# The filter network on two partition halves, and modulation steps placed behind the first filter units

## The edit

The inputs of the network get a semaphore of their own (`s_net`), `cond` another, and the load of `w3` moves ahead of the inputs that the network doesn't use. For part s the network works on 512 columns of 128 partitions: the first 512 positions on partitions 0 to 63, the other 512 on partitions 64 to 127. The last sines write both halves back to partitions 0 to 63, and the split into `hs` is made in three pieces. The sums of `w3` and the low half `W2` move from VectorE to GpSimd, and the clearing of the upper `W2` to ScalarE. The first three modulation steps, on TensorE and VectorE, move from among the network's layers to behind unit 0 (one), unit 1 (one) and the first `close` (two in place of one on TensorE). Three loads of `w_ada` move behind the loads of later windows.

```diff
...
-        w1, w2 = ph.sb("w1", [33, 64]), ph.sb("w2", [64, 128])
+        w1, w2 = ph.sb("w1", [33, 64]), ph.sb("w2", [128, 64])
...
+        s_net, s_cond, s_wz = ph.sem("net_landed"), ph.sem("cond_landed"), ph.sem("w_low_cleared")
...
                 sp.dma_start(g["Ks" if q else "Kp"][o, par * (MT if q else 1) + f, at], spec[:, n % 2, :]).then_inc(s_st[n % 2], 16)
 
             ada = Ada(ada_load)
-            sp.dma_start(z, a["z"]).then_inc(s_in, 16)
-            sp.dma_start(w1[:], a["filt_w1"]).then_inc(s_in, 16)
+            sp.dma_start(z, a["z"]).then_inc(s_net, 16)
+            sp.dma_start(w1[:], a["filt_w1"]).then_inc(s_net, 16)
             for x in range(2):
-                sp.dma_start(w2[:, 64 * x:64 * x + 64], a["filt_w2"]).then_inc(s_in, 16)
-                sp.dma_start(fb[64 * x:64 * x + 64, :], a["filt_b"]).then_inc(s_in, 16)
-            for dst, name in ((cond, "cond"), (bada, "bada"), (g["gains"], "gains"), (g["ident"], "ident"), (sel, "sel"), (sgn_f, "sgn")):
+                sp.dma_start(fb[64 * x:64 * x + 64, :], a["filt_b"]).then_inc(s_net, 16)
+            for x in range(2):
+                sp.dma_start(w2[64 * x:64 * x + 64, :], a["filt_w2"]).then_inc(s_net, 16)
+            sp.dma_start(cond[:], a["cond"]).then_inc(s_cond, 16)
+            for x in range(2):
+                sp.dma_start(w3[64 * x:64 * x + 64].rearrange("p d o f -> p (d o f)"), a["filt_w3"]).then_inc(s_w3, 16)
+            for dst, name in ((bada, "bada"), (g["gains"], "gains"), (g["ident"], "ident"), (sel, "sel"), (sgn_f, "sgn")):
                 sp.dma_start(dst[:], a[name]).then_inc(s_in, 16)
             for x, s in enumerate("ps"):
                 sp.dma_start(wmid[:, x, :], a[f"wmid_{s}"]).then_inc(s_in, 16)
                 sp.dma_start(rowf[:, x, :], a[f"rowf_{s}"]).then_inc(s_in, 16)
-            for x in range(2):
-                sp.dma_start(w3[64 * x:64 * x + 64].rearrange("p d o f -> p (d o f)"), a["filt_w3"]).then_inc(s_w3, 16)
             ada()
             win_load(0)
             basis_load(0)
...
             basis_load(1)
             ada()
             basis_load(2)
-            ada(3)
-            sp.wait_ge(s_sin, 4)
+            sp.wait_ge(s_sin, 6)
             for o in range(2):
                 sp.dma_start(skip[:, o, :], a["hyena_bias"][o:o + 1, :].to_broadcast([128, DH])).then_inc(s_skip, 16)
-            for n in range(2, PER):
+            for n in range(2, PER - 1):
                 win_load(n)
-                if n < PER - 1:
-                    ada()
+                ada()
+            ada()
             basis_load(3)
+            ada()
+            win_load(PER - 1)
+            ada()
             for o in range(2):
                 if o:
                     basis_load(NCO + 3)
...
 
             ada = Ada(ada_step)
 
-            def hidden(layer, blocks):
-                for b in blocks:
-                    c0, c1 = BLK[b]
+            def hidden_p(layer):
+                if layer:
+                    pe.wait_ge(s_sin, 1)
+                pe.matmul(pf[0][0:64, 0:ZS - ZP], w2[0:64] if layer else w1[:], (hid[0:64] if layer else z)[:, ZP:ZS],
+                          start=True, stop=True).then_inc(s_h, 1)
+
+            def hidden_s(layer):
+
+                for h in range(2):
+                    rows, out = slice(64 * h, 64 * h + 64), pf[1 + layer][64 * h:64 * h + 64, :]
                     if layer:
-                        pe.wait_ge(s_sin, 1 if b == 0 else 2)
-                    pe.matmul(pf[b][0:128 if layer else 64, 0:c1 - c0], (w2 if layer else w1)[:],
-                              (hid[0:64] if layer else z)[:, c0:c1], start=True, stop=True).then_inc(s_h, 1)
+                        pe.wait_ge(s_sin, 2)
+                        mm = pe.matmul(out, w2[rows], hid[rows, ZS:ZS + 512], start=True, stop=True)
+                    else:
+                        mm = pe.matmul(out, w1[:], z[:, ZS + 512 * h:ZS + 512 * h + 512], start=True, stop=True)
+                mm.then_inc(s_h, 1)
 
             def gen(n):
                 o, t = UNITS[n]
                 if n == 0:
-                    pe.wait_ge(s_wl, 2)
-                pe.wait_ge(s_hl, 1 if t < 0 else 2)
+                    pe.wait_ge(s_wl, 1)
+                    pe.wait_ge(s_wz, 1)
+                pe.wait_ge(s_hl, 1 if t < 0 else 3)
                 for s in range(2):
                     if n:
                         pe.wait_ge(s_AB, 2 * (n - 1) + s + 1)
...
                     mm = pe.matmul(pk[n % 2][:], sgn[ones_at(gi), :], mid_l[ones_at(gi), s, :], start=False, stop=True)
                 mm.then_inc(s_k, 1)
 
-            pe.wait_ge(s_in, 16 * 16)
-            hidden(0, (0, 1, 2))
-            ada(2)
-            hidden(1, (0,))
-            hidden(1, (1, 2))
+            pe.wait_ge(s_net, 16 * 6)
+            hidden_p(0)
+            hidden_s(0)
+            hidden_p(1)
+            hidden_s(1)
+            pe.wait_ge(s_in, 16 * 9)
+            gen(0)
             ada()
-            gen(0)
             gen(1)
+            ada()
             sums(0)
             middles()
             close(0)
-            ada()
+            ada(2)
             gen(2)
             sums(1)
             ada()
...
 
         @block.scalar
         def _(act):
-            act.wait_ge(s_in, 16 * 16)
-            act.activation(sgn[:], sgn_f[:], ACT.Copy)
+            act.wait_ge(s_cond, 16)
             act.activation(sc[:], cond[:], ACT.Silu).then_inc(s_silu, 1)
-            for layer in range(2):
-                for b, (c0, c1) in enumerate(((ZP, ZS), (ZS, ZN))):
-                    act.wait_ge(s_y, 2 * layer + b + 1)
-                    part = hid[0:128 if layer else 64, c0:c1]
-                    act.activation(part, y[0:128 if layer else 64, c0:c1], ACT.Sin).then_inc(s_sin, 1)
-                    if layer:
-                        act.wait_ge(s_sin, 3 + b)
-                        act.activation(hs[:, c0:c1], part, ACT.Copy).then_inc(s_hh, 1)
-                if layer == 0:
-                    act.wait_ge(s_ws, 2)
-                    act.activation(W1[:], wsum, ACT.Copy).then_inc(s_wh, 1)
+            for part, (rows, c0, c1) in enumerate(((64, ZP, ZS), (128, ZS, ZS + 512))):
+                act.wait_ge(s_y, part + 1)
+                act.activation(hid[0:rows, c0:c1], y[0:rows, c0:c1], ACT.Sin).then_inc(s_sin, 1)
+            act.wait_ge(s_ws, 2)
+            act.activation(W1[:], wsum, ACT.Copy).then_inc(s_wh, 1)
+            act.activation(W2[64:128], wsum[64:128], ACT.Copy, scale=0.0).then_inc(s_wz, 1)
+            act.wait_ge(s_y, 3)
+            act.wait_ge(s_h, 3)
+            act.activation(hid[0:64, ZP:ZS], y[0:64, ZP:ZS], ACT.Sin).then_inc(s_sin, 1)
+            act.wait_ge(s_sin, 3)
+            act.activation(hs[0:64, ZP:ZS], hid[0:64, ZP:ZS], ACT.Copy).then_inc(s_hh, 1)
+            act.wait_ge(s_y, 4)
+            act.wait_ge(s_h, 4)
+            for h in range(2):
+                c0 = ZS + 512 * h
+                act.activation(hid[0:64, c0:c0 + 512], y[64 * h:64 * h + 64, ZS:ZS + 512], ACT.Sin).then_inc(s_sin, 1)
+            for h in range(2):
+                c0 = ZS + 512 * h
+                act.wait_ge(s_sin, 4 + h)
+                act.activation(hs[0:64, c0:c0 + 512], hid[0:64, c0:c0 + 512], ACT.Copy).then_inc(s_hh, 1)
+            act.wait_ge(s_in, 16 * 9)
+            act.activation(sgn[:], sgn_f[:], ACT.Copy).then_inc(s_sin, 1)
 
             def absolute(n):
                 for s, out in enumerate((MA, MB[:])):
...
                         act.wait_ge(s_sum, n)
                         act.wait_ge(s_MA, n)
                     else:
-                        act.wait_ge(s_hl, 2)
+                        act.wait_ge(s_hl, 3)
                         act.wait_ge(s_AB, 2)
                     act.activation(out, AB[:, 2 * s:2 * s + 2, :], ACT.Abs).then_inc(s_abs, 1)
 
...
 
         @block.gpsimd
         def _(pool):
+            pool.wait_ge(s_w3, 32)
+            pool.tensor_tensor(wsum[:, :, 0, :], w3[:, 0], w3[:, 1], ALU.add).then_inc(s_ws, 1)
+            pool.tensor_tensor(wsum[:, :, 1, :], w3[:, 1], w3[:, 0], ALU.subtract).then_inc(s_ws, 1)
+            pool.wait_ge(s_wh, 1)
+            pool.tensor_tensor(W2[0:64], wsum[0:64], W1[0:64].bitcast(F32), ALU.subtract).then_inc(s_wl, 1)
             for n in range(len(UNITS)):
                 for s in range(2):
                     pool.wait_ge(s_AB, 2 * n + s + 1)
...
             ada = Ada(ada_out)
 
             def reduced(layer, part):
-                c0, c1 = ((ZP, ZS), (ZS, ZN))[part]
-                np_ = 128 if layer else 64
-                for b in ((0,) if part == 0 else (1, 2)):
-                    b0, b1 = BLK[b]
-                    dve.wait_ge(s_h, 3 * layer + b + 1)
-                    ins = dve.tensor_scalar(y[0:np_, b0:b1], pf[b][0:np_, 0:b1 - b0], fb[0:np_, layer:layer + 1],
-                                            fb[0:np_, 2:3], ALU.add, ALU.mult)
-                chain(ins)
```

(40 more changed lines are left out.)

## What the kernel has to compute

```python
def ada_mod(cond, w_ada, b_ada):
    m = jax.nn.silu(cond) @ w_ada + b_ada
    return jnp.split(m, N_MOD, axis=-1)

def implicit_filter_fft(length, w1, b1, w2, b2, w3, freq):
    ...
    z = jnp.concatenate([t, jnp.cos(bands * w), -jnp.sin(bands * w)], axis=-1)
    hid = jnp.sin(fr * (z @ w1.astype(f32) + b1.astype(f32)))
    hid = jnp.sin(fr * (hid @ w2.astype(f32) + b2.astype(f32)))
    filt = (hid @ w3.astype(f32)).reshape(length, 2, HYENA_ORDER, D_HYENA)
    ...
    filt = filt * window[:, None, None, :]
    fwd, bwd = filt[:, 0], filt[:, 1]
    two_sided = jnp.concatenate([fwd, jnp.zeros((1, HYENA_ORDER, D_HYENA), f32), bwd[1:][::-1]], axis=0)
    two_sided = two_sided / jnp.sum(jnp.abs(two_sided), axis=0, keepdims=True)
    return jnp.fft.rfft(two_sided, axis=0)
```

## Baseline

| | before |
|---|---|
| median of 3 runs (lowest, highest) | 3416.4 us (3412.28, 3417.86) |
| the profiled execution: its time, its span | 3407.46 us, 3405.7 us |
| TensorE busy over the span | 3194.1 us (94%) |
| from 0 to 10 us: TensorE, VectorE busy | 0.22 us, 2.05 us |
| from 10 to 50 us (sum of four stretches): TensorE, VectorE busy | 19.83 us, 31.10 us |
| from 60 to 80 us: TensorE, VectorE busy; granted clock | 8.25 us, 12.36 us; 0.57 |
| from 100 to 150 us: TensorE, VectorE busy; granted clock | 47.45 us, 32.85 us; 0.90 |

### Profiler output for the unedited kernel

The page is one execution under the profiler, slowest core; times in us unless marked ns, Lnnn a source line. Parts: engine busy times, 40 slices in busy tenths (PEclk is TensorE's granted clock), DMA queues, the critical chain, the costliest instruction groups (busy, mean ns, idle before and its releaser), DMA issues.

```text
span 3405.7 us, 54105 instructions
## 1 busy us (share of the span) xinstructions
PE 3194.1 (94%) x22270; PEld 2430.2 (71%) x22270; DVE 2196.7 (65%) x2820; ACT 1655.7 (49%) x2154; POOL 373.3 (11%) x316
## 2 busy tenths in 40 slices
PE   4898999979899894999999999999999999999996
PEld 2443788878778773777777777777777777777774
DVE  6643333167666547777777777777777777777775
ACT  1102322156412333666666666666666666666663
POOL 1210100011244131000000000000000000000010
PEclk8999999989999896999999999999999999999998
DMA  3465342254676434788778778777777777777785
GB/s 138 182 221 195 99 128 94 72 146 126 223 245 218 150 101 165 278 299 293 273 289 298 274 285 295 275 288 289 278 289 281 281 291 280 285 283 289 277 325 200
DMA packets 226034, 791.14 MB, mean 232 GB/s; under 512 B 28525, under 2 KB 35321, under 8 KB 221564
## 3 DMA queue, kind: packets, MB, share of 16 engines
q1 hardware_dynamic: 206028, 722.02, 57.3%
q0 software_dynamic: 19760, 65.65, 6.7%
HBM read 730.31 MB, written 57.26 MB: 231 GB/s over the span
## 4 chain that ended last, share of the span: by engine, by line
PE 58%; DMA 1%; DVE 1%; ACT 0%; issue 0%; POOL 0%; SPq 0%; ACTq 0%; POOLq 0%; DVEq 0%
PE exp_bank L2779 15%; PE exp_bank L2781 14%; PE exp_bank L2780 14%; PE exp_bank L2789 14%; PE exp_bank L2761 1%; DMA out_y<-exp_xb 1%; PE exp_bank L2763 1%; DMA exp_xb<-residual 0%; PE exp_bank L2747 0%; DVE g_pick L2342 0%; DVE g_pick L2341 0%; DVE g_pick L2344 0%; DVE exp_lo L2475 0%; DMA exp_xq<-hidden_rows,g_rows_q 0%; PE exp_bank L2751 0%
## 5 line engine op out<-in xcount | busy, mean ns | idle before, releaser
L2475 DVE TENSOR_TENSOR exp_lo<-exp_raw,exp_hi 128x1024 fp32r<-128x1024 f32 x1056 | 1277.4, 1223 | 249.4 <-ACT exp_hi L2471 191.0
L2471 ACT ACTIVATE exp_hi<-exp_raw 128x1024 fp32r<-128x1024 f32 x1056 | 1119.2, 1061 | 572.0 <-PE exp_bank L2781 558.4
L2779 PE MATMUL exp_bank<-exp_hi,exp_xt 128*128 128x512 f32 (+1 forms) x1536 | 588.6, 383 | 1.3 <-DVE exp_xt L2628 1.0
L2781 PE MATMUL exp_bank<-exp_hi,exp_xt 128*128 128x512 f32 (+1 forms) x1536 | 571.9, 372 | 0.0
L2780 PE MATMUL exp_bank<-exp_lo,exp_xt 128*128 128x512 f32 (+1 forms) x1536 | 571.4, 372 | 0.0
L2779 PEld LDWEIGHTS exp_bank<-exp_hi,exp_xt 128*128 128x128 f32 x1536 | 289.4, 188 | 86.9 <-issue 39.1
L2781 PEld LDWEIGHTS exp_bank<-exp_hi,exp_xt 128*128 128x128 f32 x1536 | 289.6, 189 | 52.0
L2789 PE MATMUL exp_bank<-exp_raw,exp_xtp 128*32 128x256 f32 (+1 forms) x6144 | 324.1, 363 | 0.0
L2780 PEld LDWEIGHTS exp_bank<-exp_lo,exp_xt 128*128 128x128 f32 x1536 | 290.2, 189 | 45.4
L2779 PE MATMUL exp_bank<-exp_hi,exp_hid 128*128 128x512 f32 x704 | 283.7, 403 | 10.4 <-DVE exp_lo L2475 10.4
L2781 PE MATMUL exp_bank<-exp_hi,exp_hid 128*128 128x512 f32 x704 | 275.8, 392 | 0.0
(11 more groups left out here) (407 smaller groups left out, 4294.0 us busy)
## 6 DMA issues: line engine op xcount, KB each, us to landing
exp_raw<-in_w SPq DMA_DIRECT2D x1056, 512.0 KB
hy_table<-in_basis_s POOLq DMA_DIRECT2D x64, 512.0 KB
carry_tiles<-in_w_ada SPq DMA_DIRECT2D x24, 1024.0 KB, 5.6
proj_raw<-in_w_in SPq DMA_DIRECT2D x24, 512.0 KB
filt_table<-in_kbasis_s SPq DMA_DIRECT2D x18, 512.0 KB, 6.3
spectrum_s<-filt_spec SPq DMA_DIRECT2D x34, 256.0 KB, 2.4
carry_flex<-spectrum_s SPq DMA_DIRECT2D x16, 512.0 KB
features<-proj_xr SPq DMA_DIRECT2D x12, 512.0 KB, 3.0
```

Of the source, the lines that this page charges most:

```text
L2471: act.activation(st.hi[:, n % st.ns, :], raw(n), ACT.Copy).then_inc(st.hi_done, 1)
L2475: dve.tensor_tensor(st.lo[:, n % st.ns, :], raw(n), st.hi[:, n % st.ns, :].bitcast(F32), ALU.subtract).then_inc(st.lo_done, 1)
L2779: pe.matmul(out, xh, wh, start=(k == 0), stop=False)
L2781: mm = pe.matmul(out, xl, wh, start=False, stop=(k == nk - 1))
```

## Timing with the edit

Run time went up by 2.0%.

| | before | after |
|---|---|---|
| median (lowest, highest) of 5 runs on the same chip | 3412.28 us (3411.45, 3417.86) | 3482.12 us (3479.53, 3482.58) |
| ratio after to before, 95% interval | | 1.0198 (1.0184 to 1.0212) |
| span of the profiled execution | 3405.7 us | 3477.7 us |
| TensorE busy | 3194.1 us | 3218.4 us |
| waits of `filt_pa` sums for `g_pick` | 7.2 us, 2 times | 64.7 us, 20 times |

A forecast was written before the change was run, and what follows sets the result against it. Before about 80 us one chain, inputs through two network layers to unit 0, was taken to bound the kernel. 20 us gained less 5.5 given back, less a little for later loads: 3416.4 - 14 = 3402 us, range 3395 to 3410.

The forecast's parts named there:

- one chain through the network to unit 0: Before about 80 us: landed inputs through two network layers bound the kernel; time lost at its head moves later phases forward.
- A start near 6 us: Head of the kernel: TensorE, with six input loads to wait for, starts near 6 us in place of 9.78 us.
- Unit 0 near 28 us, 20 us gained: End of the head: unit 0 starts near 28 us in place of 48.24 us, a gain of 20 us.
- the three reduction operations: Network layers: 3.72 us over 1,024 columns should halve on 512; with other operations, part s saves about 3.5 us, twice.
- GpSimd's own work: Head: the w3 sums need about 7 us on GpSimd and W2, 2,048 columns, another 7.
- forecast near 27: Head: GpSimd ends its sums and W2 near 27 us.
- The last piece of `hs`: End of the network: expected near 27 us, when GpSimd also ends.
- 5.4 us given back: Between units, two VectorE copies with adds cost 1.2 us; the second modulation step behind the first close costs about 4.2 us.
- The wait for a copy behind VectorE's reciprocal: Behind the first close: TensorE's second modulation step needs a copy VectorE makes only after its reciprocal of 3.36 us.
- Net: 20 - 5.5 = 14.5 us: Whole kernel: head gain less what is given back, less a little for later modulation loads.
- The way to a slower kernel that was named: GpSimd holds W2 far longer while late modulation weights and clock stall TensorE through transforms: some 3425 us; slower, chance 0.03.

## Looking back

### Why the prediction was wrong

The kernel became 2.0% slower where it had been predicted 0.4% faster. The cause of the measured outcome is that VectorE was left one modulation step behind TensorE. Behind the first close TensorE makes two modulation steps and VectorE one, so from there on TensorE's turning sums wait for a copy that VectorE makes only behind its next filter work: 64.7 us in 20 waits, all but 2.1 us of it behind the start of unit 2. With the one missing VectorE call put back, the changed kernel took 3399.55 us in place of 3482.12; with the same call taken out of the kernel before, that one went from 3412.98 to 3495.65 us. The two differences, 82.6 and 82.7 us, agree.

What the 77 us between the two profiled spans of the changed kernel, without and with the call (3477.7 and 3401.0 us), consist of: TensorE's turning sums wait 62.0 us longer (64.7 against 2.7), and TensorE is busy 23.7 us longer over the span (3218.4 against 3194.7) with the same number of instructions. Its other waits on VectorE from 40 to 360 us are about 9 us shorter with the lag (13.5 against 22.2), since it arrives later than they would hold it. 62.0 + 23.7 - 9 = 77. The stretch alone says the same: from the start of unit 2 to the last modulation sum the kernel takes 283.6 us with the lag and 204.1 without, and TensorE is busy 218.9 and 193.4 us of them. The longer busy time goes with the granted clock: the stretch from 150 to 200 us had 0.81 with the lag and 1.00 without it, and a product of sixteen matmuls that follows a wait of 5 us lasts 1.89 us, one without a wait 1.04 us; the turning sums ahead of them last 1.01 and 0.50 us. The Trainium skill says the same of the cause, on the page "TensorE: Matmul & The Clock Gate", under "Part 1: The HAM clock gate": the engine's clock is 1.2 or 2.4 GHz by how busy it has lately been. The trace agrees, as the two pairs of durations stand almost at 2 to 1. No run held the clock and left the waits, so the two shares are a reading of the traces; that the lag brings both is shown, as the one call took away both.

The steps of the prediction, one by one:

- That neither TensorE nor memory bandwidth bounds the stretch up to 80 us, but one chain through the network to unit 0, and that what it loses moves every later phase: held. The DMA engines were fully busy from 10 to 30 us of the kernel before (shares of 0.98 and 1.02), but the one wait of TensorE for modulation weights there, 4.00 us, ended at 18.32 us, and VectorE came to the copy of that product only at 26.27 us. With the call put back the kernel was 10.3 us ahead at unit 2 (72.42 us against 82.73), 9.4 us at the last modulation sum, and 13.4 us over the whole.
- A start near 6 us by waiting for six loads: held, 5.54 us.
- Unit 0 near 28 us, 20 us gained: mis-sized. It came at 33.63 us, 14.6 us gained. Working on 512 columns of twice the partitions did help: the three reduction operations took 2.14 us in place of 3.72, where half had been put. But three plain operations of VectorE, on one input from the on-chip buffers, took 2.51, 2.45 and 3.84 us while GpSimd ran its sums and `W2`, where one took 0.43 us with GpSimd idle. That is 7.5 us that the prediction did not have in its sum. GpSimd's own work was over-sized, 4.84 us for the sums and 4.60 for `W2` where about 7 each had been put. That it still ended at 26.93 us, as forecast near 27, is luck: it waited 5.46 us for ScalarE's part, which stood behind the first two of VectorE's long operations. The last piece of `hs`, expected at the same time, was done at 33.60 us.
- 5.4 us given back, 1.2 us for copies between the units and 4.2 us for the second step behind the first close: held, a little over-sized. From 14.6 us at unit 0 the lead fell to 10.15 us at unit 2, so 4.5 us: about 0.5 up to the close and 3.9 for the second step (from the first turning sum there to unit 2 it is 6.69 us in place of 2.76). The wait for a copy behind VectorE's reciprocal had been foreseen and came, 1.10 us.
- "Net: 20 - 5.5 = 14.5 us", as the gain of the whole kernel: the step that failed. It closed the account at unit 2 and put all that comes later at nothing; the runs showed 80 us lost there. It had noticed that TensorE makes two steps behind the first close and took for granted that VectorE's side matched. It counted no calls on VectorE. The diff has the count in it: both engines lose three steps ahead of unit 0, TensorE gets three back behind units 0 and 1 and the first close, VectorE gets two.
- The way to a slower kernel that was named, some 3425 us by late modulation weights, GpSimd holding `W2`, and the clock: fell. With all loads and all GpSimd work as changed, one call on VectorE made the kernel faster than before. Only the clock has a part, and it came back with that call too.

So the change without the slip was worth nearly what had been forecast, 13.4 us for 14, and the missing call cost six times that. That the two figures lie so near each other is partly luck: at unit 2 the lead was 10.3 us and not 14.5, at the last modulation sum it was 9.4, and the two profiled spans differ by 4.7 us. Where the rest was gained no trace shows; by its interval the 13.4 us may be 9.6 to 19.1.

### What to carry to other kernels

When two engines pass a ring of steps to each other in program order, count the calls of each side up to every place where the other waits, before and after the change. A side that is one call short can lose nothing where it happens and charge a wait at most later steps. Here unit 2 still started 10 us early, the 18 waits came behind it, and one call cost 82.6 us of 3400. In the profile it shows as a wait on an operation of 0.4 us whose input had been ready long before; what stands ahead of it on its engine is what is really waited for. And work moved to GpSimd is not always free for VectorE, as the three operations that lost 7.5 us here show: look at which VectorE operations it will run beside.

### What the hardware showed

VectorE's TENSOR_SCALAR of 128x512 in 32 bits, with its input in the on-chip buffers, ended each time about 0.3 us after GpSimd's operation: 14.66 us after GpSimd's 14.38, 17.15 after 16.86, 27.21 after 26.93. The changed kernel with the call put back shows the same three times. Next to them, at 27.24 us with GpSimd idle, the same form took 0.43 us. The operation that reads `filt_pf`, TensorE's result memory, ran in 0.81 us beside GpSimd's `W2` (at 22.52 us) and in 0.80 us with GpSimd idle but for its last 0.07 us (at 11.32 us), so not every form is held. The Trainium skill, on the page "SBUF — State Buffer" under "Who interferes with whom", has VectorE's fast two-port modes and GpSimd take one shared pair of ports, and "the other **fully blocks**". By that rule a TENSOR_SCALAR in such a mode that comes second would go on only when GpSimd's instruction is over. This trace agrees in all three cases: GpSimd had started first each time, and VectorE's operation ended 0.28 or 0.29 us behind it, however long it had stood. As the form alone takes 0.43 us, a part of it must still have run beside GpSimd. No kernel was run with that work back on VectorE, so what the blocking costs the whole kernel was not measured.
